# Stage borders of a decoder block on eight cores: head 0's projections inside retention, two heads kept in SBUF, squares added in pairs

### Which function is being tuned?

```python
def rmsnorm(x, g):                       # EPS = 1e-6, in float32
    return x * lax.rsqrt(jnp.mean(x * x, axis=-1, keepdims=True) + EPS) * g

def modulate(x, g, shift, scale):
    return rmsnorm(x, g) * (1 + scale[:, None, :]) + shift[:, None, :]

def swiglu(h, w_in, w_out):
    a, b = jnp.split(h @ w_in, 2, axis=-1)
    return (jax.nn.silu(a) * b) @ w_out
...
    # retention, per head and chunk of 128 tokens
    def step(R, inp):
        qc, kc, vc = inp
        intra = jnp.einsum('bhcd,bhsd->bhcs', qc, kc) * decay_intra
        o = (jnp.einsum('bhcs,bhse->bhce', intra, vc)
             + jnp.einsum('bhcd,bhde->bhce', qc, R) * xi)
        R = R * g_chunk + jnp.einsum('bhsd,bhse->bhde', kc * zeta, vc)
        return R, o
...
    # diff attention, per head and block of 128 queries
        s = jnp.einsum('bhmqd,bhmkd->bhmqk', qb, k) * scale + bias[None, :, None]
        s = jnp.where(dist >= 0, s, -jnp.inf)
        p = jax.nn.softmax(s, axis=-1)
        a = p[:, :, 0] - lam * p[:, :, 1]
        return jnp.einsum('bhqk,bhkd->bhqd', a, v)
...
    # reference(): mod = silu(c) @ w_cond + b_cond, nine vectors
        h = modulate(x, g_norm[l, 0], mod[:, 0, 0], mod[:, 0, 1])
        x = x + 0.5 * mod[:, 0, 2][:, None, :] * swiglu(h, w_ffn1_in[l], w_ffn1_out[l])
        h = modulate(x, g_norm[l, 1], mod[:, 1, 0], mod[:, 1, 1])
        rq, rk, rv, rg, dq, dk_, dv_, gates = jnp.split(h @ w_in[l], SPLIT_POINTS, axis=-1)
        # ro: retention, normalized per head; do: diff attention, rmsnorm per head
        y_ret = (jax.nn.silu(rg) * ro) @ w_ret_out[l]
        y_diff = do.reshape(B, S, DIFF_V_W).astype(x.dtype) @ w_diff_out[l]
        gates = jax.nn.sigmoid(gates.reshape(B, S, N_BRANCH, D))
        y = gates[:, :, 0] * y_ret + gates[:, :, 1] * y_diff
        x = x + mod[:, 1, 2][:, None, :] * (y @ w_out[l])
        h = modulate(x, g_norm[l, 2], mod[:, 2, 0], mod[:, 2, 1])
        x = x + 0.5 * mod[:, 2, 2][:, None, :] * swiglu(h, w_ffn2_in[l], w_ffn2_out[l])
    return rmsnorm(x, g_final)
```

### Which lines change?

- **Start.** GpSimd waits for x's transposes ahead of the load of FFN1's second weight chunk.
- **Squares in pairs** (the norms behind FFN1 and FFN2): four buffers of squares; GpSimd adds two, TensorE sums 16 pairs instead of 32 squares. Square root, reciprocal and normalization come two groups and one or two groups later.
- **Retention's banks.** The first seven projections use banks 0 to 6, the later ones 0 and 1 as before.
- **VectorE's order in a retention step**: state of q - 1, mask of q, kT of q + 4, statistics of q - 1, the normal of q - 2, the gate of q - 3. The transposes of the gated output lag four steps.
- **Head 0's projections** of diff attention stand in the steps 60 to 63, three in each, in banks 0 and 1. Their weights are loaded from step 48, the next head's and three memsets are issued in GpSimd's step 59, the ALiBi rows follow block 14's stores on SP; the sets of Q, K, V trade places (`qkv_set`) and the memory is laid out anew. The waits at the head of diff attention are split up.
- **Epilogue.** The factor -lambda moves from an operation of its own ahead of d_oall into the sum behind it.
- **Merge.** Heads 6 and 7 stay in d_dst; m_din holds six heads; m_gin of step 0 is loaded during diff attention; step 0 does both halves' gates and retention products ahead of the diff products.
- **Merge to FFN2.** Reciprocals of blocks 0 and 1 at k = 28 and 30, the norm of block 0 at k = 29, of block 1 in k = 31; the statistics and squares of blocks 2 and 3 ahead of FFN2's first activation.

The diff, cut to its core (the new functions `dve_ret_state`, `dve_ret_stats`, `pe_merge_gate` and `pe_merge_ret` hold the lines that stood in the loops):

```diff
     pool_ffn_in(pool, d, t, s, 0, 0)
+    pool.wait_ge(s.x_tr, 24)
     pool_ffn_in(pool, d, t, s, 0, 1)
...
+def pool_norm_pairs(pool, t, s, i):
+    for m in range(16):
+        pool.wait_ge(s.n_sq[i], 2 * m + 2)
+        a = t.sq[2 * m % 4]
+        pool.tensor_tensor(out=a[:, :], in0=a[:, :], in1=t.sq[2 * m % 4 + 1][:, :], op=ALU.add).then_inc(s.n_add[i], 1)
...
+    pe.wait_ge(s.n_add[i], m + 1)
+    pe.matmul(stat_bank(t, i, tb)[:, :], lhsT=t.ones32[:, :], rhs=t.sq[2 * m % 4][:, :], start=j == 0,
+              stop=j == 3).then_inc(s.n_mm[i], 1)
...
     for c, tb in SEG[1:]:
-        if i == 2 and (c, tb) in ((1, 0), (1, 1)):
-            pe_norm_mm(pe, t, s, 2 + tb)
...
-        if i == 2 and (c, tb) == (0, 1):
-            act_norm_squares(act, t, s, 2, 3)
-            act_norm_sd(act, t, s, 2, 2)
...
-        if dc8 >= 2:
-            pe_norm_part(pe, t, s, i + 1, dc8 - 2)
+        if dc8 >= 4 and dc8 % 2 == 0:
+            pe_norm_pair(pe, t, s, i + 1, dc8 // 2 - 2)
...
         dve_ffn_res(dve, t, s, i, 128 + dc8)
-        if tb and dc == 2:
+        if tb and dc == 4:
             dve_norm_rstd(dve, t, s, i + 1, tb - 1)
-        if tb and 3 <= dc < 7:
-            dve_norm_x(dve, t, s, i + 1, tb - 1, 2 * (dc - 3))
-            dve_norm_x(dve, t, s, i + 1, tb - 1, 2 * (dc - 3) + 1)
+        if tb and dc >= 4:
+            dve_norm_x(dve, t, s, i + 1, tb - 1, 2 * (dc - 4))
+            dve_norm_x(dve, t, s, i + 1, tb - 1, 2 * (dc - 4) + 1)
         if i == 2 and tb >= 2 and dc >= 4:
...
+def r_bank(t, p):
+    return t.ps[p if p < 7 else p % 2]
+def r_bank_free(pe, s, p):
+    if p >= 9:
+        r_wait_proj(pe, s, p - 2)
+    elif p >= 7:
+        r_wait_proj(pe, s, p % 2)
...
+            if h == 3:
+                pool_diff_load(pool, d, t, s, 0)
+        if q == 59:
+            pool.wait_ge(s.r_pj, 192)
+            pool_diff_clear(pool, t, s, 1)
+            pool_diff_load(pool, d, t, s, 1)
...
+        else:
+            for i in range(3 * (q - 60), 3 * (q - 59)):
+                pe_diff_proj(pe, t, s, 0, i)
...
-        if q >= 3:
-            pe_ret_tg(pe, t, s, q - 3)
+        if q >= 4:
+            pe_ret_tg(pe, t, s, q - 4)
+    pe_ret_tg(pe, t, s, 60)
...
             dve_ret_kT(dve, t, s, q)
     for q in range(64):
-        h, n, j = q // 16, q % 16, q % 2
-        gam = 1.0 - 2.0 ** (-5 - h)
+        if q >= 1:
+            dve_ret_state(dve, t, s, q - 1)
         dve.wait_ge(s.r_qk, q + 1)
...
         if q + 4 < 64 and q % 4 >= 2:
             dve_ret_kT(dve, t, s, q + 4)
+        if q >= 60:
+            if q == 60:
+                dve.wait_ge(s.d_z, 3)
+            for i in range(3 * (q - 60), 3 * (q - 59)):
+                dve_diff_evac(dve, t, s, 0, i)
         if q >= 1:
-            dve_ret_nm(dve, t, s, q - 1)
+            dve_ret_stats(dve, t, s, q - 1)
         if q >= 2:
-            dve_ret_e2(dve, t, s, q - 2)
...
+            dve_ret_nm(dve, t, s, q - 2)
+        if q >= 3:
+            dve_ret_e2(dve, t, s, q - 3)
+    dve_ret_stats(dve, t, s, 63)
+    dve_ret_nm(dve, t, s, 62)
+    dve_ret_e2(dve, t, s, 61)
...
+        if b == 14:
+            sp.wait_ge(s.d_z, 3)
+            sp_diff_ali(sp, d, t, s, 0)
...
+def pool_diff_clear(pool, t, s, k):
+    pool.memset(t.d_Q[k][1][0:64, :], 0.0).then_inc(s.d_z, 1)
+    pool.memset(t.d_K[k][1][0:64, :], 0.0).then_inc(s.d_z, 1)
+    pool.memset(t.d_V[k][:, :, 128:129], 1.0).then_inc(s.d_z, 1)
 def pool_diff(pool, d, t, s):
-    pool_diff_load(pool, d, t, s, 0)
...
-    pool.wait_ge(s.r_gst, 64)
-    pool.wait_ge(s.rsp[0], 32 * 8)
-    pool.wait_ge(s.rsp[1], 32 * 8)
-    for k in range(2):
...
 def sp_diff(sp, d, t, s):
     sp.wait_ge(s.d_z, 6)
-    sp_diff_ali(sp, d, t, s, 0)
     sp_diff_ali(sp, d, t, s, 1)
+    sp.wait_ge(s.rsp[0], 32 * 8)
+    sp.wait_ge(s.rsp[1], 32 * 8)
+    sp.dma_start(out=t.m_gin[0][:, :, :], in_=d.ret_sp[0]).then_inc(s.m_gi[0], 16)
...
-        sp.wait_ge(s.d_dt[0], 32 * (h + 1))
-        sp.wait_ge(s.d_dt[1], 32 * (h + 1))
-        sp.dma_start(out=d.diff_sp[:, :, h, :].rearrange("b p t -> p b t"),
-                     in_=t.d_dst[h % 2][:, :].rearrange("p (b t) -> p b t", b=8)).then_inc(s.dsp[h % 2], 16)
+        if h < 6:
+            sp.wait_ge(s.d_dt[0], 32 * (h + 1))
...
-    for i in range(12):
-        pe_diff_proj(pe, t, s, 0, i)
-    pe.wait_ge(s.d_mset, 1)
...
+            if g == 1:
+                pe.wait_ge(s.r_osb, 64)
             pe_diff_scores(pe, t, s, g)
+            if g == 2:
+                pe.wait_ge(s.r_gst, 64)
...
+        if g == LAG:
+            pe.wait_ge(s.r_R, 240)
+            pe.wait_ge(s.d_mset, 1)
...
 def act_diff(act, t, s):
-    act.wait_ge(s.d_z, 6)
+    act.wait_ge(s.r_bn, 64)
+    act.wait_ge(s.r_gtd, 64)
+    act.wait_ge(s.rsp[0], 32 * 8)
...
-    dve.wait_ge(s.d_e, 2 * e + 1)
-    dve.tensor_scalar(out=r[:, 4:8], in0=r[:, 4:8], scalar1=t.neglam[:, 0:1], scalar2=None, op0=ALU.mult).then_inc(s.d_e, 1)
-    dve.wait_ge(s.d_e, 2 * e + 2)
+    dve.wait_ge(s.d_e, e + 1)
...
-    dve.tensor_tensor(out=t.d_o[:, :, :], in0=t.d_oall[:, 0:4, :], in1=t.d_oall[:, 4:8, :], op=ALU.add).then_inc(s.d_o_, 1)
+    dve.scalar_tensor_tensor(out=t.d_o[:, :, :], in0=t.d_oall[:, 4:8, :], scalar=t.neglam[:, 0:1],
+                             in1=t.d_oall[:, 0:4, :], op0=ALU.mult, op1=ALU.add).then_inc(s.d_o_, 1)
...
-        pool.wait_ge(s.d_pv, 8 * NU)
+        pool.wait_ge(s.d_pv, 7 * NU)
...
 def sp_merge(sp, d, t, s):
-    sp.wait_ge(s.rsp[0], 32 * 8)
-    sp.wait_ge(s.rsp[1], 32 * 8)
-    sp.wait_ge(s.dsp[0], 16 * 4)
-    sp.wait_ge(s.dsp[1], 16 * 4)
-    sp.wait_ge(s.d_nrm, 8 * NB)
+    sp.wait_ge(s.d_pv, 8 * NU)
+    sp.wait_ge(s.dsp[0], 16 * 3)
+    sp.wait_ge(s.dsp[1], 16 * 3)
     for k in range(32):
         if k >= 2:
             sp.wait_ge(s.m_pd, 2 * (k - 1))
-        sp.dma_start(out=t.m_gin[k % 2][:, :, :], in_=d.ret_sp[k % 8]).then_inc(s.m_gi[k % 2], 16)
-        sp.dma_start(out=t.m_din[k % 2][:, :, :], in_=d.diff_sp[k % 8]).then_inc(s.m_di[k % 2], 16)
+        sp.dma_start(out=t.m_din[k % 2][:, :, :], in_=d.diff_sp[k % 8][:, 0:6, :]).then_inc(s.m_di[k % 2], 16)
+        if k:
+            sp.dma_start(out=t.m_gin[k % 2][:, :, :], in_=d.ret_sp[k % 8]).then_inc(s.m_gi[k % 2], 16)
...
+def pe_merge_diff(pe, t, s, k, yc):
+    ys = slice(yc * 128, (yc + 1) * 128)
+    wdo = m_weights(t, k // 8)[1]
+    m_bank_free(pe, s, k, 4 * yc + 3)
+    if yc == 0:
+        pe.wait_ge(s.m_di[k % 2], 16 * (k // 2 + 1))
+        if k < 8 and k % 2 == 0:
+            pe.wait_ge(s.d_dt[k // 2 % 2], 16 * (15 + k // 4))
+    for kc in range(8):
+        rhs = t.m_din[k % 2][:, kc, :] if kc < 6 else t.d_dst[kc - 6][:, tsl(k % 8, TB)]
+        i = pe.matmul(t.ps[4 * yc + 3][:, 0:TB], lhsT=wdo[:, kc, ys], rhs=rhs, start=kc == 0, stop=kc == 7)
+    i.then_inc(s.m_pd, 1)
...
+            if k == 0 and yc == 1:
+                pe.wait_ge(s.d_oall, 8 * NB)
+            for g in range(2):
+                pe_merge_gate(pe, t, s, k, yc, g)
+            pe_merge_ret(pe, t, s, k, yc)
+            if k:
+                pe_merge_diff(pe, t, s, k, yc)
+        if k == 0:
+            for yc in range(2):
+                pe_merge_diff(pe, t, s, k, yc)
...
+            if k == 31:
+                for dc in range(4 * yc, 4 * yc + 4):
+                    act_norm_h(act, t, s, 2, 1, dc)
         if k in (28, 30):
             act_norm_sd(act, t, s, 2, (k - 28) // 2)
-        if k == 30:
+        if k == 29:
             act_norm_block(act, t, s, 2, 0)
...
+            if k == 31:
+                for dc in range(4 * yc, 4 * yc + 4):
+                    dve_norm_x(dve, t, s, 2, 1, dc)
         if tb > 0:
             dve_merge_out(dve, t, s, k - 1)
+        if k in (28, 30):
+            dve_norm_rstd(dve, t, s, 2, (k - 28) // 2)
         if k == 29:
-            dve_norm_block(dve, t, s, 2, 0)
+            for dc in range(KC):
+                dve_norm_x(dve, t, s, 2, 0, dc)
...
 def pe_ffn2_first(pe, t, s):
+    pe_norm_mm(pe, t, s, 2)
     pe_ffn_in(pe, t, s, 2, 0, 0)
 def act_ffn2_first(act, t, s):
-    act_norm_block(act, t, s, 2, 1)
+    act_norm_sd(act, t, s, 2, 2)
+    act_norm_squares(act, t, s, 2, 3)
     act_ffn_in(act, t, s, 2, 0, 0)
 def dve_ffn2_first(dve, t, s):
-    dve_norm_block(dve, t, s, 2, 1)
     dve_ffn_in(dve, t, s, 2, 0, 0)
```

239 lines of the change are left out of this document (126 added, 113 removed).

### What did one profiled run look like?

The page is one execution under the profiler, slowest core; times in us unless marked ns, Lnnn a source line. Parts: engine busy times, 40 slices in busy tenths (PEclk is TensorE's granted clock), DMA queues, the critical chain, the costliest instruction groups (busy, mean ns, idle before and its releaser), DMA issues.

```text
span 2653.8 us, 43536 instructions; the slowest of 8 cores (2645.5 to 2653.8 us)
## 1 busy us (share of the span) xinstructions
PE 2347.0 (88%) x15280; PEld 1320.6 (50%) x15280; DVE 1233.7 (46%) x2308; ACT 854.0 (32%) x1328; POOL 212.3 (8%) x252
## 2 busy tenths in 40 slices
PE   6779999998988888768988998499998779999997
PEld 3333444443444444336666666388886333444444
DVE  1424442344455555545555554155554444443345
ACT  3421001134444444425555556211113431011122
POOL 1000000000010100021111101000002300000000
PEclk9889999998999999979999999699999889999999
DMA  9545553531013310041322204647753313113003
GB/s 210 79 57 86 80 80 48 80 48 16 9 29 52 53 36 17 17 55 16 36 38 34 31 19 67 123 152 191 191 168 120 48 29 52 32 17 48 16 2 126
DMA packets 170000, 173.12 MB, mean 65 GB/s; under 512 B 47232, under 2 KB 148608, under 8 KB 165696
## 3 DMA queue, kind: packets, MB, share of 16 engines
q0 software_dynamic: 111136, 85.01, 23.6%
q1 hardware_dynamic: 58656, 85.34, 10.2%
HBM read 230.16 MB, written 20.97 MB: 95 GB/s over the span
## 4 chain that ended last, share of the span: by engine, by line
PE 71%; DVE 13%; issue 6%; ACT 4%; DMA 3%; POOL 2%; DVEq 0%; SPq 0%; ACTq 0%; POOLq 0%
PE psum L506 11%; PE psum L477 11%; PE psum L483 11%; PE psum L807 7%; PE psum L1393 4%; PE psum L1385 4%; PE psum L1175 3%; PE psum L1158 3%; PE psum L1134 3%; PE psum L804 2%; PE psum L1138 2%; PE psum L1365 2%; PE psum L1398 2%; PE psum L361 2%; DVE r_R L991 2%
## 5 line engine op out<-in xcount | busy, mean ns | idle before, releaser
L477 PE MATMUL psum<-hT,wA 128*128 128x512 bf16 x1408 | 346.1, 390 | 44.0 <-ACT sa L532 32.7
L542 DVE TENSOR_TENSOR actb<-psum,sa 128x512 bf16<-128x512 f32 x176 | 121.1, 692 | 504.1 <-PE psum L483 476.9
L1211 ACT ACTIVATE d_P<-psum 128x1024 bf16<-128x1024 f32 (+1 forms) x320 | 275.8, 894 | 213.3 <-PE psum L1158 130.0
L483 PE MATMUL psum<-hT,wA 128*128 128x512 bf16 x1408 | 335.9, 382 | 0.0
L506 PE MATMUL psum<-actb,wB 128*128 128x512 bf16 x1408 | 324.4, 379 | 7.2 <-DVE actb L542 2.0
L532 ACT ACTIVATE sa<-psum 128x512 bf16<-128x512 f32 x176 | 104.3, 597 | 697.2 <-PE psum L477 697.1
L551 DVE SCALAR_TENSOR_TENSOR xT<-psum,gatef,xT 128x512 f32<-128x512 f32 x320 | 234.7, 749 | 102.6 <-PE psum L506 80.0
L477 PEld LDWEIGHTS psum<-hT,wA 128*128 128x128 bf16 x1408 | 139.2, 100 | 217.8 <-issue 62.5
L506 PEld LDWEIGHTS psum<-actb,wB 128*128 128x128 bf16 x1408 | 133.6, 98 | 200.3 <-issue 62.3
L483 PEld LDWEIGHTS psum<-hT,wA 128*128 128x128 bf16 x1408 | 139.0, 99 | 170.6 <-issue 7.9
L1175 PE MATMUL psum<-d_V,d_P 128*128 128x129 bf16 x2176 | 183.5, 226 | 29.5 <-DVE d_oall L1242 29.5
(11 more groups left out here) (139 smaller groups left out, 2919.7 us busy)
## 6 DMA issues: line engine op xcount, KB each, us to landing
m_gin<-ret_sp SPq DMA_DIRECT2D x32, 1024.0 KB, 4.9
wA<-w_ffn_in POOLq DMA_DIRECT2D x20, 1024.0 KB, 15.8
m_din<-diff_sp SPq DMA_DIRECT2D x32, 512.0 KB, 6.1
wC<-w_cond POOLq DMA_DIRECT2D x14, 1024.0 KB, 10.1
wB<-w_ffn_out POOLq DMA_DIRECT2D x10, 1024.0 KB, 10.4
xs<-x SPq DMA_DIRECT2D x16, 512.0 KB, 11.6
ret_sp<-r_gst SPq DMA_DIRECT2D x32, 256.0 KB, 2.9
out<-ost SPq DMA_DIRECT2D x16, 512.0 KB, 2.7
```

The costliest lines, as they stand in the source:

```text
L477: a = pe.matmul(pa[:, :], lhsT=wa[:, kc, ft * 128:(ft + 1) * 128], rhs=t.hT[:, kc, tsl(tb)], start=kc == 0, stop=kc == KC - 1)
L483: b = pe.matmul(pb[:, :], lhsT=wb[:, kc, ft * 128:(ft + 1) * 128], rhs=t.hT[:, kc, tsl(tb)], start=kc == 0, stop=kc == KC - 1)
L542: dve.tensor_tensor(out=t.actb[c % 2][:, ft, tsl(tb)], in0=t.ps[2 + n % 2][:, :], in1=t.sa[n % 2][:, :], op=ALU.mult).then_inc(s.f_act[i], 1)
L1211: act.activation(out=t.d_P[g % 4][:, :, off:512], in_=t.psum[:, 1024 * (g % 2):1024 * (g % 2 + 1)].rearrange("p (m c) -> p m c", m=2)[:, : ...
```

### How long did it take before?

| | us |
|---|---|
| median of 3 runs | 2660.97 (2659.16 to 2896.8) |
| profiled execution, device time | 2655.61 |
| its span on the slowest core (core 1) | 2653.8 |
| spans of the 8 cores | 2645.5 to 2653.8 |
| PE busy in the span | 2347.0 (88%) |
| DVE, ACT, POOL busy | 1233.7, 854.0, 212.3 |

### Faster or slower?

Change in run time: -4.7%.

The changed kernel takes 2537.8 us against 2663.3 for the kernel before on the same chip (means of three executions each): **0.953 of it, 95% interval 0.950 to 0.956**. On a second chip the ratio was 0.955 (0.953 to 0.956; 2537.0 us). Forecast were 2530 and a range of 2500 to 2575.

What follows compares the result with a forecast made beforehand. The prediction took TensorE to set the pace wherever it has work, with time to win only in its waits or in work taken from it; stage savings summed to 127.5 us off 2655.6, giving 2530 as a median, range 2500 to 2575.

Steps and rivals of the forecast that it cites:

- C: Steady retention: with VectorE doing the state first, TensorE's wait for the kT move goes; -50 us (-40 to -54).
- D: Retention to diff attention: head 0's projections move into steps 60 to 63, VectorE becomes the bound; -23.5 us (-13 to -29).
- F: Diff attention to merge: gate and retention products run at once, the diff heads' load lands earlier; -23 us (-15 to -31).
- B: Entry of retention: with seven banks, five more projections move into the third projection's wait; -6 us (-3 to -9).
- H: FFN2's last chunk: pairs save about 6 us in blocks 0 and 1, less later costs; -2.5 us (+4 to -6).
- Rival 1: Retention's stall moves instead of going, since the kT margin is only .2 us; 2545 to 2555 us, chance .12.
- Rival 2: The borders around diff attention refill, their transfers each landing 12 us later; 2553 us, chance .10.
- A: FFN1's last chunk: pairs take 16 sums of .86 us off TensorE's path, less some lateness; -11 us (-7 to -14.7).
- The rule weighed in A: FFN1's last chunk: GpSimd's adds lock VectorE's port for whole instructions; 16.7 us for 12 adds, by the row 6.
- E: Diff attention's epilogues: one operation fewer ahead of d_oall saves .34 us before 17 TensorE waits; -4.5 us (-2 to -6).
- G: Merge to FFN2: the 5.71 us wait at FFN2's start goes, with the slow products behind it; -7 us (0 to -10).

Runs made afterwards that it cites:

- the run with one column: The changed kernel with GpSimd adding only one column of each pair of squares: 2533.8 us, 0.954 of the kernel before.

### Why was the prediction right, and where it was not?

The sum held: -127.5 forecast, -118.3 and -126.9 on core 1 in the two profiled executions (to the last tile's transpose), 2530 against 2538 (2528 and .2% make 2533). It held because each of its large terms (C, D, F) was a wait of TensorE read from the rows, whose next chain had been written out step by step. In part it was luck: in the first execution C and B gave 6.4 more than forecast and hid most of the 10.2 by which H was wrong.

- **C** (-50, measured -54.6) was right down to the times in the step; the old orders alone bring 48.5 us of wait back. Rival 1 did not decide, though only .19 us of the margin were left.
- **F** (-23, measured -23.5 and -26.4) was right, with the load behind SP's last transpose as the last releaser. What it did not see is that this place was free to choose: 12.5 us more lay in this stretch, 14 in the time.
- **D** (-23.5, measured -20.8 and -19.9): VectorE is the bound of the last steps, and the drain and the memsets took what was said; the steps 59 to 63 took 36.0 us where about 33 were forecast, so the size of VectorE's work in them was the term that was short.
- **Rival 2** did not come either: the load of F was used 8.9 after its issue, and at the end of D the first score follows the last transposes of the gate, not a transfer.
- **B** (-6) was 1.8 too small; the two banks cost 8.8. **A** (-11, measured -11.2 and -9.4) came out, in part by luck: the loss of 3.6 that I had put on late pairs is of that size, but it is the wait of a block's first sum for the root of the block before.
- **The rule weighed in A.** The rows do show the collision (an add of 1.27 takes 1.53), but its price for VectorE is 1 us in all by the run with one column, and 1.3 by the four normalizations that are longer. The 6 us of which I counted half were too much: only 10 adds of 32 meet a normalization. The Trainium skill's "SBUF - State Buffer", section "SBUF: two separate sides", names such an exclusive lock; the lengthened adds and normalizations agree with it, the 16.7 us that I had worked out from it do not appear, because few adds meet a normalization.
- **E** (-4.5) was mis-sized: .34 times 17 presumes that each of the waits is longer than that. Seven vanished, of .16 to .29; nine of the other ten fell by about .3. Measured -2.9 and -4.2, and 1.5 to 2.8 came back with the factor.
- **G** (-7): -6.8 and -7.0.
- **H is the step that failed**, its sign included: forecast -2.5, measured +7.7 and +3.6, outside +4 in one execution. Split at VectorE's residual adds (L551, L562), blocks 0 and 1 saved 3.4 and 3.5 where 6 were forecast, blocks 2 and 3 took 9.1 and 5.2 longer where 2 were, and the last chain 2.0 and 1.9 where 1.4 was. Of "rstd's 3.34 now stands ahead of the first tile's move, of which I count 1 in each" the place was right and the size wrong: TensorE waits 3.43 for that move, once in each block, and behind the wait the products run at the lower clock, so that the next tiles are late too. At the fifth residual of block 2 the changed kernel is 6.1 us ahead of the kernel before (first execution), at the sixth, behind the reciprocal, .5. Moving the tiles out first, on ScalarE and VectorE, takes 15 to 19 us off that stretch, part of it waits that the kernel before had too.

Why the stretch is 113.3 with pairs as with single squares once the order is right: with pairs the last residual comes 89.1 us after the last input product, with single squares 90.9, and from there the last tile takes 20.6 and 18.9. So pairs win 1.8 in the groups and lose 1.7 behind them, 1.6 of it ahead of the last reciprocal, where the add stands in the chain. That they win so little in the groups goes with the two waits of 2.38, one of 2.2 for a root, and the clock of .94.

### What carries over to other kernels?

Price a moved operation by all that stands behind it in its engine's order, at full length, and look which result TensorE asks for next; then put that result first. An order edit on engines that are half idle (SP's loads, ScalarE's and VectorE's copies) was worth as much here as a whole part of the change. Work taken from TensorE counts only where TensorE is what the stretch waits for.

### What was unexpected of the hardware?

Where work was taken from TensorE and single waits for other engines grew longer (from 1.4 us to as much as 3.4), its granted clock fell: over the groups of FFN2's last chunk 1.00 with single squares (the kernel before and two runs), .89 and .93 with pairs, where eight products took 3.5 to 3.6 us instead of 1.89 behind a wait of 2.3 to 3.4 us. In retention, 99% busy or more on each of the eight cores, it stayed at 1.00. The m_din load took 8.9 us from issue to use behind the issue of the second quarter's weights and under 6.8 ahead of it.
